# A 64-expert MoE kernel: the queue of weight loads, the first casts and the split of the low parts between VectorE and GpSimd

## Chip, cores and metric

One core of one Trainium2 chip runs the whole program. The metric is the device time of one execution in microseconds (us); less is better. Times of single instructions come from one profiled execution.

## What is computed

One layer of an encoder for 512 tokens of width 1024: a token mixer, then a mixture of experts. The part around the change is the second half:

```
h = rmsnorm(x, g_ffn) * (1 + sc2) + sh2
y = swiglu(h, ws_gate, ws_up, ws_down)              # shared expert
for each of 64 experts e:                           # 8 experts per token, width 256
    tok = tokens routed to e
    y[tok] += w * (silu(h[tok] @ we_gate[e]) * (h[tok] @ we_up[e])) @ we_down[e]
out = rmsnorm(x + gt2 * y, g_final)
```

Every expert has 1 MB each of gate, up and down weights in float32, and each is read once. An expert with more than 128 tokens gets a further block; two such overflow blocks are always provided for behind the 64 experts.

## The kernel before

Each engine has a program of its own, written out in order, and semaphores tie the programs together. The order of the instructions on an engine is thus that of the source. Over the experts all engines run in *periods*: `period(i, k)` for expert e = 6i + k. Six periods are unrolled, and a loop repeats them.

In period e, TensorE (PE) does in this order: two transposes of the activations of e-1 (line L1996), the transposes of the gathered rows of e+2 (`rows`, L1974), the down product of e-1 (`down`, L2008), the small product that turns a one-hot table into the token slots of e+4 (`slots`, L1963), and the gate and up products of e+1 (`gate_up`, L1988). "A period" below is the time from one `gate_up` to the next.

`gate_up` is done in three passes to keep float32 precision: the weights are split into a rounded high part and a low part, and so are the rows; 24 matmuls per expert form high x high, high x low and low x high. The high part `gu_hi` is a cast on ScalarE (ACT, `high_quarter`, L925), in four quarters of 128x1024. The low part `gu_lo` is weights minus high part, written over the weights: `low_quarter`, on VectorE (DVE, L1474) for three quarters and on GpSimd (POOL, through `lo_part`, L648) for the fourth. `gate_up(n)` waits for both, by `dve_elo` and `pool_elo`.

VectorE does in period e: the copy of the transposed activations (L1486), the activations (L1479, L1482), the low part of the rows (`rows_low`, L1466 twice), the one-hot table of e+4 (`one_hot`, L1445), two low quarters of e+2, the output of e-1 (`y_out`, L1493 and L1494), the indices of e+4 (`indices`, L1454 and L1461), and the third low quarter. GpSimd does: the gather of the rows of e+4 (L711), which waits for those indices, the scatter of the output of e-1 (L719), and its low quarter of e+2.

The DMA queue of SyncE (SP) loads the weights. There are three buffers (`RING`). `w_expert(e, k, reused)` waits on `pe_gu` until the gate and up products of e-3 are done, requests gate and up of e (L536), waits on `pe_dn` until the down product of e-3 is done, and requests down of e (L539). SP works in order, so the gate request of the next expert stands behind this second wait.

Ahead of the loop over the experts stand the output projection (L1886), the transposes of the normed tokens (`h2_transposes`, L1867), the router (L1876), the shared expert (`shared_products`, L1897; `shared_down`, L1913), the choice of experts on VectorE (L1333 to L1388), and the first slots, indices and gathers. The shared expert's three weight matrices are counted by one semaphore, `s_wsh`. Its down weights go to `wd[2]`, and are requested (L572) behind a wait for the last normed tokens (`dve_h2r`).

Of the kernel before, what the change touches and what calls it, by code (L numbers as in the profile page):

```python
# [120 lines left out]
def build(nc, x, c, w_ada, b_ada, g_mix, w_in, b_gate, rpb, w_pa, w_pb, w_o, g_ffn, w_router, e_bias,  # L121
# [7 lines left out]
    with ExitStack() as ctx:  # L129
# [3 lines left out]
        def sem(name):  # L133
            return ctx.enter_context(nc.semaphore(name))
# [176 lines left out]
        s_wsh = sem("s_wsh")  # L311
        s_wr = sem("s_wr")
        s_gfin = sem("s_gfin")
        s_wgu = [sem(f"s_wgu_{i}") for i in range(4)]
        s_wd = [sem(f"s_wd_{i}") for i in range(4)]
        s_xn = [sem(f"s_xn_{i}") for i in range(2)]
        s_gather = [sem(f"s_gather_{i}") for i in range(4)]
        s_scatter = [sem(f"s_scatter_{i}") for i in range(4)]
        s_pair = [[sem(f"s_pair_{i}_{j}") for j in range(PBUF)] for i in range(3)]
        s_out = sem("s_out")  # L320

# [64 lines left out]
        dve_ysh = sem("dve_ysh")  # L386
        dve_zx = sem("dve_zx")
        s_md = sem("s_md")
        s_mrow = sem("s_mrow")
        dve_h2r = sem("dve_h2r")  # L390
        act_ehi = sem("act_ehi")
# [63 lines left out]
        def _(sp):  # L455
# [113 lines left out]

            sp.wait_ge(pe_wo, 2 * NT)  # L570
            sp.wait_ge(dve_u, 4 * NT)
            sp.dma_start(wd[2], ws_down[0].rearrange("(k p) f -> p k f", p=P)).then_inc(s_wsh, 16)  # L572
            w_down(0, 0)
            sp.dma_start(gfin[:], g_final.partition_broadcast(P)).then_inc(s_gfin, 16)
            w_down(1, 1)

            sp.wait_ge(pe_sh, 4)
            w_gate_up(2, 2)
            sp.wait_ge(pe_sh, 4 + 2 * NT)
            w_down(2, 2)  # L580
            with sp.Fori(1, NE // RING) as i:
                for k in range(RING):
                    w_expert(RING * i + k, k, RING * i + k - 2)
            w_expert(NE - 1, 0, NE - 3)

            sp.wait_ge(dve_list, 1)
            for k in range(OVF):
                e = sp.value_load(ovlist[0:1, k:k + 1], min_val=0, max_val=NE - 1)
                w_expert(e, k + 1, NE - 2 + k)
# [35 lines left out]
        def _(pool):  # L625
# [96 lines left out]
            def low_quarter(n, s, b, q):  # L722

                return lo_part(quarters(gu_lo[s])[:, :, q], quarters(gu_full[s])[:, :, q], quarters(gu_hi[b])[:, :, q],
                               act_ehi, QUARTERS * n + q + 1, pool_elo if q == QUARTERS - 1 else pool_part)

            def period(i, k):
                e = TURN * i + k
                if not isinstance(e, int) or e + AHEAD < NE + OVF:
                    gather(e + AHEAD, (k + AHEAD) % RING)  # L730
                if not isinstance(e, int) or e:
                    scatter(e - 1, (k - 1) % RING)
                low_quarter(e + 2, (k + 2) % RING, k % 2, QUARTERS - 1)

            for q in range(QUARTERS):
                low_quarter(0, 0, 0, q)
            low_quarter(1, 1, 1, QUARTERS - 1)
            for i in range(2):
                pool.wait_ge(s_xn[i], 32)
            for e in range(AHEAD):  # L740
# [13 lines left out]
            with pool.If(passes > 1):  # L754
                with pool.Fori(0, passes - 1) as i:
                    for k in range(OVF):
                        scatter(NE + 2 * i + k, k + 1)
                        gather(NE + 2 * i + 2 + k, k + 1)
                    for k in range(OVF):
                        low_quarter(NE + 2 * i + 2 + k, k + 1, k, QUARTERS - 1)  # L760
# [6 lines left out]
        def _(act):  # L767
# [124 lines left out]
            for n in range(NT):  # L892
                if n:
                    h2_out(n - 1)
                act.wait_ge(dve_u, 4 * n + 4)
                sum_squares(x2[:, n, :], xs[:, n, :], n, act_ss)
                act.wait_ge(dve_var, 2 + n)
                act.activation(rt[:, n:n + 1], var[:, n:n + 1], ACT.Sqrt).then_inc(act_sd, 1)
            h2_out(NT - 1)

            act.wait_ge(pe_rt, 1)
# [19 lines left out]
            def high_quarter(n, s, b, q, loads):  # L921

                if q == 0:
                    act.wait_ge(s_wgu[s], 32 * loads)
                act.copy(quarters(gu_hi[b])[:, :, q], quarters(gu_full[s])[:, :, q]).then_inc(act_ehi, 1)  # L925

            def tanh(n, b):
                act.wait_ge(pe_gu, n + 1)
# [20 lines left out]
                        y_out(e - 1, (k - 1) % RING, e - 1,  # L949
                              None if isinstance(e, int) and e <= RING else 16 * (2 * i + (k - 1) // RING))  # L950

            for q in range(QUARTERS):
                high_quarter(0, 0, 0, q, 1)
            for q in range(QUARTERS):
                high_quarter(1, 1, 1, q, 1)
            for b in range(2):
                rows_high(b, b)
                shared_out(4 * b)
# [40 lines left out]
        def _(dve):  # L999
# [502 lines left out]
            def period(i, k):  # L1502
                e = TURN * i + k
                first = isinstance(e, int) and e == 0
                ahead = not isinstance(e, int) or e + AHEAD < NE + OVF
                if not first:
                    act_transposed(e - 1, (k - 1) % 2)
                activations(e, k % 2)
                rows_low(e + 2, k % 2)
                if isinstance(e, int) and NE - AHEAD <= e < NE + OVF - AHEAD:  # L1510
                    j = e + AHEAD - NE
                    one_hot(e + AHEAD, k, dve.value_load(ovlist[0:1, j:j + 1], min_val=0, max_val=NE - 1),
                            dve.value_load(ovlist[0:1, 32 + j:33 + j], min_val=0, max_val=3))
                elif ahead:
                    one_hot(e + AHEAD, k, e + AHEAD, None)
                for q in range(QUARTERS - 2):
                    low_quarter(e + 2, (k + 2) % RING, k % 2, q)
                if not first:
                    y_out(e - 1, (k - 1) % RING, e - 1,
                          None if isinstance(e, int) and e <= RING else 16 * (2 * i + (k - 1) // RING))  # L1520
                if ahead:
                    indices(e + AHEAD, (k + AHEAD) % RING, k % 2, e + AHEAD, 16 * (2 * i + (k + AHEAD) // RING))
                low_quarter(e + 2, (k + 2) % RING, k % 2, QUARTERS - 2).then_inc(dve_elo, 1)
                if isinstance(e, int) and e < NT:

# [24 lines left out]
            shared_out(5)  # L1550
            shared_out(7)
            overflow_list()
            for q in range(QUARTERS - 1):
                ins = low_quarter(1, 1, 1, q)
            ins.then_inc(dve_elo, 1)
            for k in range(TURN):
# [9 lines left out]
            def overflow_pass(i, more):  # L1566

                if more:
                    ahead = [overflow_block(2 * i + 2 + k) for k in range(OVF)]
                    for k in range(OVF):  # L1570
                        one_hot(NE + 2 * i + 2 + k, k, *ahead[k])
                activations(NE + 2 * i, 0)
                act_transposed(NE + 2 * i, 0)
                activations(NE + 2 * i + 1, 1)
                for k in range(OVF):
                    if k:
                        act_transposed(NE + 2 * i + k, k)
                    y_out(NE + 2 * i + k, k + 1, NE + k, i * 16 + NE // RING * 16)
                    if more:

                        dve.wait_ge(dve_y, NE + 2 * i + k + 1)
                        dve.wait_ge(act_y, NE + 2 * i + k + 1)
                        indices(NE + 2 * i + 2 + k, k + 1, k, NE + k, i * 16 + (NE // RING + 1) * 16)
                if more:
                    for k in range(OVF):
                        for q in range(QUARTERS - 1):
# [36 lines left out]
        def _(pe):  # L1623
# [276 lines left out]
                    mm.then_inc(pe_sh, 1)  # L1900


            pe.wait_ge(s_wsh, 48)
            shared_products(0, 0, 0, KD, 0, NT - 1)
            h2_transposes(NT - 1)
            router(NT - 1)
# [128 lines left out]
            slots(2, 2, 2)  # L2035

            pe.wait_ge(dve_sh, 2)
            rows(0, 0, 16)
            slots(3, 3, 3)
            shared_down(0)  # L2040
# [76 lines left out]
```

## Time and profile before

| | us |
|---|---|
| median of 3 runs | 1430.46 (1428.02 to 1431.44) |
| the profiled execution, its own time | 1438.87 |
| its span (first to last instruction) | 1437.1 |
| PE busy in the span | 1280.5 (89%) |
| VectorE busy | 842.4 (59%) |
| ScalarE busy | 551.5 (38%) |
| GpSimd busy | 478.4 (33%) |

The granted TensorE clock averages 0.957 of full speed. Times in the rows below count from the start of the span. Busy shares say which engine has much to do; what sets the time at one place is read from the waits and from the chain of work.

### The profile page before, as it was taken

The numbers are of one execution on the slowest core, as the hardware profiler recorded it, in microseconds if no ns is written. First come the engines' busy times: TensorE is split into PE (matmuls) and PEld (weight loads), VectorE is DVE, ScalarE is ACT, GpSimd is POOL, SyncE is SP. The second block draws the span as 40 slices with busy tenths as digits, with TensorE's granted clock in tenths as the row PEclk, the third lists the DMA queues.
The fourth block names the chain that finished last, engine by engine and source line by source line (L and its number), as shares of the span: only waits on it lengthen the run. The fifth ranks groups of instructions, "written<-read, shape, count | busy, mean of one in ns | idle before, by whom it ended". The sixth has DMA issues, their size and how long they took to land.

```text
span 1437.1 us, 16722 instructions
## 1 busy us (share of the span) xinstructions
PE 1280.5 (89%) x5462; PEld 888.1 (62%) x5463; DVE 842.4 (59%) x1503; ACT 551.5 (38%) x856; POOL 478.4 (33%) x326
## 2 busy tenths in 40 slices
PE   1999999999999978688999999999999999989756
PEld 1778787777764444366666666676666666666522
DVE  8446303433533335477777777777778777776327
ACT  3332223433310110334545555555555545544311
POOL 1334443235430000423433344344433343343200
PEclk8899999999999997899999999999999999999878
DMA  9767332122152412247888887888889889888368
GB/s 350 229 221 261 119 88 60 45 81 83 45 196 96 206 56 83 85 189 296 325 326 321 316 319 310 322 322 315 321 313 352 314 334 361 320 325 309 147 222 307
DMA packets 118096, 333.72 MB, mean 232 GB/s; under 512 B 18691, under 2 KB 67362, under 8 KB 89250
## 3 DMA queue, kind: packets, MB, share of 16 engines
q1 hardware_dynamic: 97936, 299.48, 55.7%
q0 software_dynamic: 19008, 33.60, 6.6%
q8 instruction: 27, 0.44, 0.1%
q10 hardware_dynamic: 1106, 0.05, 0.0%
q14 instruction: 19, 0.16, 0.0%
HBM read 328.82 MB, written 39.90 MB: 257 GB/s over the span
## 4 chain that ended last, share of the span: by engine, by line
PE 44%; DMA 12%; DVE 10%; issue 4%; ACT 4%; POOL 2%; SPq 1%; DVEq 0%; ACTq 0%; POOLq 0%
PE bank L1988 17%; DMA arena<-in_we_up 9%; PE bank L2008 8%; DVE arena L1445 4%; PE bank L1886 3%; PE bank L1974 3%; PE bank L1691 2%; PE bank L1849 2%; DMA arena<-pair_dram 2%; ACT gu_hi L925 2%; DVE gu_lo L1474 1%; PE bank L1897 1%; PE bank L1913 1%; PE bank L1963 1%; PE bank L1803 1%
## 5 line engine op out<-in xcount | busy, mean ns | idle before, releaser
L925 ACT CAST gu_hi<-arena 128x1024 fp32r<-128x1024 f32 x264 | 262.5, 1045 | 163.9 <-DMA arena<-in_we_up 163.7
L1474 DVE TENSOR_TENSOR gu_lo<-arena,gu_hi 128x1024 fp32r<-128x1024 f32 x195 | 235.0, 1233 | 91.4 <-ACT gu_hi L925 91.3
L2008 PE MATMUL bank<-arena 128*128 128x512 f32 x528 | 245.1, 608 | 20.7 <-DVE arena L1486 20.6
L711 POOL DMA_INDIRECT arena<-xn_dram,idx_t x66 | 83.9, 1271 | 425.8 <-DVE idx_t L1461 413.6
L648 POOL TENSOR_TENSOR gu_lo<-arena,gu_hi 128x1024 fp32r<-128x1024 f32 x69 | 164.3, 2383 | 167.8 <-ACT gu_hi L925 166.2
L1988 PE MATMUL bank<-gu_hi,rows_h 128*128 128x512 f32 x528 | 214.3, 406 | 6.6 <-POOL gu_lo L648 3.1
L1988 PE MATMUL bank<-gu_hi,rows_l 128*128 128x512 f32 x528 | 209.3, 396 | 0.0
L1988 PE MATMUL bank<-gu_lo,rows_h 128*128 128x512 f32 x528 | 208.6, 395 | 0.0
L648 POOL TENSOR_TENSOR w_lo<-arena,w_hi 128x1024 fp32r<-128x1024 f32 x46 | 119.9, 2608 | 223.4 <-ACT w_hi L795 223.4
L2008 PEld LDWEIGHTS bank<-arena 128*128 128x128 f32 x528 | 97.2, 194 | 122.6 <-issue 100.6
L1691 PE MATMUL bank<-h_hi,w_hi 128*128 128x512 f32 x368 | 149.3, 406 | 3.1 <-POOL w_lo L648 2.9
L1691 PE MATMUL bank<-h_hi,w_lo 128*128 128x512 f32 x368 | 146.3, 398 | 0.0
L1691 PE MATMUL bank<-h_lo,w_hi 128*128 128x512 f32 x368 | 146.2, 397 | 0.0
L1988 PEld LDWEIGHTS bank<-gu_hi,rows_h 128*128 128x128 f32 x528 | 100.6, 191 | 29.4 <-issue 7.0
L1988 PEld LDWEIGHTS bank<-gu_hi,rows_l 128*128 128x128 f32 x528 | 100.7, 191 | 21.7
L1988 PEld LDWEIGHTS bank<-gu_lo,rows_h 128*128 128x128 f32 x528 | 100.8, 191 | 19.4 <-issue 0.2
L1466 DVE TENSOR_TENSOR rows_l<-bank,rows_h 128x512 fp32r<-128x512 f32 x132 | 84.9, 685 | 25.8 <-ACT rows_h L918 25.6
L795 ACT CAST w_hi<-arena 128x1024 fp32r<-128x1024 f32 x46 | 48.0, 1044 | 135.1 <-DMA arena<-in_w_in 135.1
L1445 DVE TENSOR_TENSOR arena<-arena,posm 128x512 bf16<-128x512 f32 (+1 forms) x66 | 96.0, 1455 | 2.0 <-issue 2.0
L918 ACT CAST rows_h<-bank 128x512 fp32r<-128x512 f32 x132 | 70.9, 589 | 59.8 <-PE bank L1974 59.8
L719 POOL DMA_INDIRECT pair_dram<-arena,idx_r x66 | 67.2, 1018 | 57.1 <-DVE arena L1494 38.5
L1691 PEld LDWEIGHTS bank<-h_hi,w_hi 128*128 128x128 f32 x368 | 69.7, 189 | 22.7 <-POOL w_lo L648 5.3
(278 smaller groups left out, 1616.9 us busy)
## 6 DMA issues: line engine op xcount, KB each, us to landing
arena<-in_we_gate SPq DMA_DIRECT2D x66, 1024.0 KB, 7.2
arena<-in_we_up SPq DMA_DIRECT2D x66, 1024.0 KB, 10.0
arena<-in_we_down SPq DMA_DIRECT2D x66, 1024.0 KB, 5.4
arena<-in_w_ada SPq DMA_DIRECT2D x24, 1024.0 KB, 7.1
arena<-in_w_in SPq DMA_DIRECT2D x46, 512.0 KB, 4.2
arena<-pair_dram SPq DMA_DIRECT2D x4, 2048.0 KB, 17.1
arena<-pair_dram SPq DMA_DIRECT2D x8, 1024.0 KB, 15.3
arena<-in_w_o SPq DMA_DIRECT2D x1, 4096.0 KB, 15.8
```

Of the source, the lines that this page charges most:

```text
L648: pool.tensor_tensor(lo, full, hi.bitcast(F32), ALU.subtract).then_inc(done, 1)
L711: pool.indirect_dma_start(xg[k], None, xn_dram, bass.IndirectOffsetOnAxis(ap=idx_t[:, k, :], axis=0), bounds_check=last_token, oob_is_err= ...
L719: pool.indirect_dma_start(pair_dram, bass.IndirectOffsetOnAxis(ap=idx_r[:, k, :], axis=0), ysb[k], None, bounds_check=last_pair, oob_is_er ...
L795: act.copy(w_hi[u % WSLOTS], w_full[u % WSLOTS]).then_inc(act_whi, 1)
L918: act.copy(rows_h[b][:, 4 * h:4 * h + 4, :], bank[h][:, :].rearrange("p (k s) -> p k s", k=4)).then_inc(act_ht, 1)
L925: act.copy(quarters(gu_hi[b])[:, :, q], quarters(gu_full[s])[:, :, q]).then_inc(act_ehi, 1)
L1445: dve.tensor_tensor(onehot[k % 2], ids, place, ALU.is_equal).then_inc(dve_oh, 1)
L1466: ins = dve.tensor_tensor(rows_l[b][:, 4 * h:4 * h + 4, :], bank[h][:, :].rearrange("p (k s) -> p k s", k=4), rows_h[b][:, 4 * h:4 * h + 4 ...
L1474: return dve.tensor_tensor(quarters(gu_lo[s])[:, :, q], quarters(gu_full[s])[:, :, q], quarters(gu_hi[b])[:, :, q].bitcast(F32), ALU.subtract)
L1691: mm = pe.matmul(ps_proj[u % 2][:, :], w[u % WSLOTS][:, P * k:P * k + P], h[:, k, :], start=(i == 0), stop=(i == 3 * KD - 1))
L1988: mm = pe.matmul(bank[2 + b][:, :], h[b][:, j, :], w[:, :, j, :], start=(j == 0 and i == 0), stop=(j == KD - 1 and i == 2))
L2008: mm = pe.matmul(bank[4 + i][:, :], aT[b][:, j, :], wd[s][:, j, 512 * i:512 * i + 512], start=(j == 0), stop=(j == 1))
```

## The change

Four things are changed.

1. SP's queue. `w_gate_up_next(e, k)` and `w_down_next(e, k)` have the waits of before, one each, and stand in another order: the gate and up request of expert e comes ahead of the down request of e-1. The last experts and the two overflow blocks follow the same pattern.
2. The shared expert's down weights get a semaphore of their own, `s_wsd`. The shared gate and up products wait for the gate and up weights alone; the down weights are waited for ahead of `rows(0)`.
3. ScalarE casts experts 0 and 1 ahead of `h2_out(NT - 1)`, the copy of the last transposed tokens, and no longer behind the shared expert's tanh.
4. GpSimd takes two of the four low quarters of every expert (2 and 3), VectorE two (0 and 1). In VectorE's period `one_hot` moves ahead of `rows_low`, one low quarter stands ahead of `y_out` and one behind `indices`.

The diff, cut to its core:

```
@@ sync
-            sp.dma_start(wd[2], ws_down[0].rearrange("(k p) f -> p k f", p=P)).then_inc(s_wsh, 16)
+            sp.dma_start(wd[2], ws_down[0].rearrange("(k p) f -> p k f", p=P)).then_inc(s_wsd, 16)
...
             sp.wait_ge(pe_sh, 4)
             w_gate_up(2, 2)
+            def w_gate_up_next(e, k):
+                sp.wait_ge(pe_gu, e - 2)
+                w_gate_up(e, k)
+            def w_down_next(e, k):
+                sp.wait_ge(pe_dn, e - 2)
+                w_down(e, k)
+            w_gate_up_next(3, 0)
             sp.wait_ge(pe_sh, 4 + 2 * NT)
             w_down(2, 2)
+            w_gate_up_next(4, 1)
+            w_down_next(3, 0)
+            w_gate_up_next(5, 2)
+            w_down_next(4, 1)
-            with sp.Fori(1, NE // RING) as i:
+            with sp.Fori(2, NE // RING) as i:
                 for k in range(RING):
-                    w_expert(RING * i + k, k, RING * i + k - 2)
-            w_expert(NE - 1, 0, NE - 3)
+                    w_gate_up_next(RING * i + k, k)
+                    w_down_next(RING * i + k - 1, (k - 1) % RING)
...
@@ gpsimd, period
-                low_quarter(e + 2, (k + 2) % RING, k % 2, QUARTERS - 1)
+                for q in range(2, QUARTERS):
+                    low_quarter(e + 2, (k + 2) % RING, k % 2, q)
@@ scalar
+            for n in range(2):
+                for q in range(QUARTERS):
+                    high_quarter(n, n, n, q, 1)
             h2_out(NT - 1)
...
-            for q in range(QUARTERS):
-                high_quarter(0, 0, 0, q, 1)
-            for q in range(QUARTERS):
-                high_quarter(1, 1, 1, q, 1)
@@ vector, period
                 activations(e, k % 2)
-                rows_low(e + 2, k % 2)
...
-                for q in range(QUARTERS - 2):
-                    low_quarter(e + 2, (k + 2) % RING, k % 2, q)
+                rows_low(e + 2, k % 2)
+                low_quarter(e + 2, (k + 2) % RING, k % 2, 0)
...
-                low_quarter(e + 2, (k + 2) % RING, k % 2, QUARTERS - 2).then_inc(dve_elo, 1)
+                low_quarter(e + 2, (k + 2) % RING, k % 2, 1).then_inc(dve_elo, 1)
@@ tensor
-            pe.wait_ge(s_wsh, 48)
+            pe.wait_ge(s_wsh, 32)
...
             pe.wait_ge(dve_sh, 2)
+            pe.wait_ge(s_wsd, 16)
             rows(0, 0, 16)
```

On SyncE, from the requests of expert 2 on, before (L536 is a gate or up request, L539 a down request; ISA, REGISTER_ALU and the branch are the sequencer's):

```order
L536 DMA arena<-in_we_gate 128x2048
L536 DMA arena<-in_we_up 128x2048
L539 DMA arena<-in_we_down 128x2048
L581 UNCONDITIONAL_BRANCH
L581 ISA
L536 ISA
L536 DMA arena<-in_we_gate 128x2048
L536 DMA arena<-in_we_up 128x2048
L539 DMA arena<-in_we_down 128x2048
```

In the changed program (L537 and L540) the rows from the same place are:

```order
L537 DMA arena<-in_we_gate 128x2048
L537 DMA arena<-in_we_up 128x2048
L537 DMA arena<-in_we_gate 128x2048
L537 DMA arena<-in_we_up 128x2048
L540 DMA arena<-in_we_down 128x2048
L537 DMA arena<-in_we_gate 128x2048
L537 DMA arena<-in_we_up 128x2048
L540 DMA arena<-in_we_down 128x2048
```

The kinds alternate as before, but each down request is now that of the expert before the gate and up requests ahead of it.

On VectorE, in a period of the loop, from the second activation (L1482) to the output (L1493), before:

```order
L1482 TENSOR_TENSOR arena<-arena,bank 128x256
L1465 ISA
L1466 TENSOR_TENSOR rows_l_64<-bank,rows_h_62 128x512
L1465 REGISTER_ALU
L1466 TENSOR_TENSOR rows_l_64<-bank,rows_h_62 128x512
L1445 ISA
L1445 TENSOR_TENSOR arena<-arena,posm 128x512
L1473 REGISTER_ALU
L1474 TENSOR_TENSOR gu_lo_57<-arena,gu_hi_60 128x2x512
L1473 REGISTER_ALU
L1474 TENSOR_TENSOR gu_lo_57<-arena,gu_hi_60 128x2x512
L1493 ISA
```

In the changed program (L1510 the activation, L1473 the one-hot table, L1494 the rows' low part, L1502 the low quarter, L1521 the output):

```order
L1510 TENSOR_TENSOR arena<-arena,bank 128x256
L1473 ISA
L1473 TENSOR_TENSOR arena<-arena,posm 128x512
L1493 ISA
L1494 TENSOR_TENSOR rows_l_64<-bank,rows_h_62 128x512
L1493 REGISTER_ALU
L1494 TENSOR_TENSOR rows_l_64<-bank,rows_h_62 128x512
L1501 REGISTER_ALU
L1502 TENSOR_TENSOR gu_lo_57<-arena,gu_hi_60 128x2x512
L1521 ISA
```

The one-hot table moved ahead of the rows, and of the low quarters ahead of the output one is left. Behind the indices one follows, before and now.

On ScalarE, between the last tokens' root (L898) and the first gathered rows (L918), before:

```order
L898 ACTIVATE rt<-var 128x1
L889 COPY arena<-bank 128x4x128
L902 ACT_TABLE_LOAD
L902 ACTIVATE arena<-bank 128x256
L907 ACTIVATE arena<-bank 128x512 x2
L925 CAST gu_hi_60<-arena 128x2x512 x4
L925 CAST gu_hi_61<-arena 128x2x512 x4
L918 CAST rows_h_62<-bank 128x512 x2
```

And in the changed program (L926 the root, L932 the casts, L917 the copy of `h2_out`):

```order
L926 ACTIVATE rt<-var 128x1
L932 CAST gu_hi_60<-arena 128x2x512 x4
L932 CAST gu_hi_61<-arena 128x2x512 x4
L917 COPY arena<-bank 128x4x128
L940 ACT_TABLE_LOAD
L940 ACTIVATE arena<-bank 128x256
L945 ACTIVATE arena<-bank 128x512 x2
L956 CAST rows_h_62<-bank 128x512 x2
```

The eight casts moved from behind the shared expert's tanh (L907) to ahead of the copy that the last tokens' transposes wait for.

## Rows read from the trace of the kernel before

**Rows 1.** One window: length; PE, PEld, DVE, ACT, POOL busy; clock; DMA share, GB/s.

```profile
614.00:1328.00 714.00, 671.78 (x2885) 468.89 (x2885) 529.80 (x823) 368.06 (x498) 288.58 (x185) 0.99 0.83 317
```

**Rows 2.** Chain of work that ended last: start, us, what.

```profile
614.86 5.69 PE bank L1988 x24
...
1031.93 5.57 PE bank L1988 x24
...
1042.09 0.33 SPq L539
...
1317.64 5.74 PE bank L1988 x24
```

**Rows 3.** Waits, 614 to 1328 us: who for whom, us in total, times, longest.

```profile
ACT gu_hi L925 <- DMA arena<-in_we_up: 154.8, 57, 4.9
...
PE bank L1963 <- DVE arena L1445: 25.4, 25, 2.6
```

**Rows 4.** DMA issues, 614 to 1328 us; the last figure is us to landing.

```profile
arena<-in_we_up SPq DMA_DIRECT2D x62, 1024.0 KB, 9.9
arena<-in_we_down SPq DMA_DIRECT2D x62, 1024.0 KB, 5.4
```

**Rows 5.** Timeline of VectorE, 1257 to 1271 us: start, us, instruction, idle before.

```profile
1257.71 4.62 DVE L1474 TENSOR_TENSOR gu_lo<-arena,gu_hi 128x1024 fp32r<-128x1024 f32 x2 [1.61 <-ACT gu_hi L925]
...
1263.28 0.15 DVE L1461 TENSOR_SCALAR idx_t<-info 128x1 uint32 x1
...
1268.48 0.42 DVE L1482 TENSOR_TENSOR arena<-arena,bank 128x256 f32<-128x256 f32 x1
1269.21 1.29 DVE L1466 TENSOR_TENSOR rows_l<-bank,rows_h 128x512 fp32r<-128x512 f32 x2 [0.30 <-ACT rows_h L918]
```

**Rows 6.** Timeline of GpSimd, 1257 to 1270 us.

```profile
1257.76 2.36 POOL L648 TENSOR_TENSOR gu_lo<-arena,gu_hi 128x1024 fp32r<-128x1024 f32 x1
1264.23 1.28 POOL L711 DMA_INDIRECT arena<-xn_dram,idx_t  x1 [4.12 <-DVE idx_t L1461]
1265.82 1.01 POOL L719 DMA_INDIRECT pair_dram<-arena,idx_r  x1 [0.30 <-issue]
1266.86 2.39 POOL L648 TENSOR_TENSOR gu_lo<-arena,gu_hi 128x1024 fp32r<-128x1024 f32 x1
```

**Rows 7.** Timeline of GpSimd, 575 to 600 us.

```profile
576.41 12.50 POOL L648 TENSOR_TENSOR gu_lo<-arena,gu_hi 128x1024 fp32r<-128x1024 f32 x5 [166.21 <-ACT gu_hi L925]
589.09 1.26 POOL L711 DMA_INDIRECT arena<-xn_dram,idx_t  x1 [0.18 <-issue]
```

**Rows 8.** Timeline of VectorE at 533 us, and 574 to 585 us.

```profile
533.05 1.22 DVE L1322 TENSOR_TENSOR arena<-arena 128x1024 f32<-128x1024 f32 x1
...
575.08 0.15 DVE L1461 TENSOR_SCALAR idx_t<-info 128x1 uint32<-128x1 f32 x1
...
576.52 2.80 DVE L1445 TENSOR_TENSOR arena<-arena,posm 128x512 bf16<-128x512 f32 x1
...
583.12 0.69 DVE L1423 TENSOR_TENSOR arena<-arena,bank 128x512 f32<-128x512 f32 x1
```

**Rows 9.** Timeline of PE, ahead of the experts.

```profile
540.32 8.48 PE L1897 MATMUL bank<-arena 128*128 128x384 f32 x16 [10.98 <-DMA arena<-in_ws_down]
...
593.78 1.95 PE L1974 MATMUL bank<-ident,arena 128*128 128x128 f32 x8 [11.70 <-DMA arena<-xn_dram,idx_t]
```

**Rows 10.** Timeline of ScalarE, ahead of the experts and at their end.

```profile
530.46 0.20 ACT L898 ACTIVATE rt<-var 128x1 f32<-128x1 f32 x1 [0.22 <-DVE var L1057]
...
549.72 0.58 ACT L889 COPY arena<-bank 128x512 f32<-128x512 f32 x1 [19.06 <-PE bank L1867]
...
575.29 7.66 ACT L925 CAST gu_hi<-arena 128x1024 fp32r<-128x1024 f32 x8
...
1341.18 1.99 ACT L925 CAST gu_hi<-arena 128x1024 fp32r<-128x1024 f32 x2 [5.27 <-DMA arena<-in_we_up]
```

**Rows 11.** Chain at the end of the experts.

```profile
1346.86 6.26 PE bank L2008 x8
```

More of the change, by code:

```diff
@@ L313, in build @@
         s_gfin = sem("s_gfin")
-        s_wgu = [sem(f"s_wgu_{i}") for i in range(4)]
-        s_wd = [sem(f"s_wd_{i}") for i in range(4)]
+        s_wgu = [sem(f"s_wgu_{i}") for i in range(RING)]
+        s_wd = [sem(f"s_wd_{i}") for i in range(RING)]
         s_xn = [sem(f"s_xn_{i}") for i in range(2)]
-        s_gather = [sem(f"s_gather_{i}") for i in range(4)]
-        s_scatter = [sem(f"s_scatter_{i}") for i in range(4)]
+        s_gather = [sem(f"s_gather_{i}") for i in range(RING)]
+        s_scatter = [sem(f"s_scatter_{i}") for i in range(RING)]
         s_pair = [[sem(f"s_pair_{i}_{j}") for j in range(PBUF)] for i in range(3)]
@@ L388, in build @@
         s_md = sem("s_md")
+        s_wsd = sem("s_wsd")
         s_mrow = sem("s_mrow")
@@ L578, in _ @@
             w_gate_up(2, 2)
+            def w_gate_up_next(e, k):
[5 more added lines that the diff above has]
+            w_gate_up_next(3, 0)
             sp.wait_ge(pe_sh, 4 + 2 * NT)
             w_down(2, 2)
-            with sp.Fori(1, NE // RING) as i:
+            w_gate_up_next(4, 1)
[3 more added lines that the diff above has]
+            with sp.Fori(2, NE // RING) as i:
                 for k in range(RING):
-                    w_expert(RING * i + k, k, RING * i + k - 2)
-            w_expert(NE - 1, 0, NE - 3)
+                    w_gate_up_next(RING * i + k, k)
+                    w_down_next(RING * i + k - 1, (k - 1) % RING)
+            w_gate_up_next(NE - 1, 0)
+            w_down_next(NE - 2, 2)
             sp.wait_ge(dve_list, 1)
-            for k in range(OVF):
-                e = sp.value_load(ovlist[0:1, k:k + 1], min_val=0, max_val=NE - 1)
-                w_expert(e, k + 1, NE - 2 + k)
+            e0, e1 = [sp.value_load(ovlist[0:1, k:k + 1], min_val=0, max_val=NE - 1) for k in range(OVF)]
+            sp.wait_ge(pe_gu, NE - 2)
+            w_gate_up(e0, 1)
+            w_down_next(NE - 1, 0)
+            sp.wait_ge(pe_gu, NE - 1)
+            w_gate_up(e1, 2)
+            sp.wait_ge(pe_dn, NE - 2)
+            w_down(e0, 1)
+            sp.wait_ge(pe_dn, NE - 1)
+            w_down(e1, 2)
             passes = sp.value_load(ovlist[0:1, 65:66], min_val=0, max_val=16)
@@ L732, in period @@
                     scatter(e - 1, (k - 1) % RING)
-                low_quarter(e + 2, (k + 2) % RING, k % 2, QUARTERS - 1)
+                for q in range(2, QUARTERS):
+                    low_quarter(e + 2, (k + 2) % RING, k % 2, q)
             for q in range(QUARTERS):
                 low_quarter(0, 0, 0, q)
-            low_quarter(1, 1, 1, QUARTERS - 1)
+            for q in range(2, QUARTERS):
+                low_quarter(1, 1, 1, q)
             for i in range(2):
@@ L759, in _ @@
                     for k in range(OVF):
-                        low_quarter(NE + 2 * i + 2 + k, k + 1, k, QUARTERS - 1)
+                        for q in range(2, QUARTERS):
+                            low_quarter(NE + 2 * i + 2 + k, k + 1, k, q)
             with pool.If(passes > 0):
@@ L898, in _, with high_quarter @@
                 act.activation(rt[:, n:n + 1], var[:, n:n + 1], ACT.Sqrt).then_inc(act_sd, 1)
+            def high_quarter(n, s, b, q, loads):
+                if q == 0:
+                    act.wait_ge(s_wgu[s], 32 * loads)
+                act.copy(quarters(gu_hi[b])[:, :, q], quarters(gu_full[s])[:, :, q]).then_inc(act_ehi, 1)
+            for n in range(2):
+                for q in range(QUARTERS):
+                    high_quarter(n, n, n, q, 1)
             h2_out(NT - 1)
@@ L919, in rows_high @@
                              bank[h][:, :].rearrange("p (k s) -> p k s", k=4)).then_inc(act_ht, 1)
[L921 to L925, printed above, removed]
             def tanh(n, b):
@@ L1552, in _ @@
             overflow_list()
-            for q in range(QUARTERS - 1):
+            for q in range(2):
                 ins = low_quarter(1, 1, 1, q)
@@ L1585, in overflow_pass @@
                     for k in range(OVF):
-                        for q in range(QUARTERS - 1):
+                        for q in range(2):
                             ins = low_quarter(NE + 2 * i + 2 + k, k + 1, k, q)
```

## The prediction

> **What bounds the kernel now.** I read the window over the experts first, then the chain of work, the waits, the DMA issues, and at last the timelines of the engines at the places where the chain turns. The window [rows 1] shows an almost full PE, 671.8 of 714 us busy, at a clock of 0.99; GpSimd has 288.6, VectorE 529.8. The chain [rows 2] gives the pace: `gate_up` starts at 614.86 for expert 0 and at 1317.64 for expert 62, so 62 periods take 702.8 us, 11.33 each. A period in which PE waits for nothing is there too: from `gate_up` at 1031.93 to the end of `down` at 1042.1, plus 0.1 for the slots, 10.2. So about 1.1 us of a period is waiting or its overlap, and 62 of these are 70 us: that is all that the experts' loop has to give.
>
> Who waits for whom [rows 3]: 57 times the first cast of an expert waited for the up weights, 154.8 us in all, 2.7 each. ScalarE is not the bound, but the low parts, VectorE's output and GpSimd's gather stand behind that cast. PE itself waited 25 times, 25.4 us, for the one-hot table. The up weights land 9.9 us after their request, a down request 5.4 after its own [rows 4]: gate and up are requested right behind a down load, at 1042.1 [rows 2], half a period after the gate-up products that freed the buffer.
>
> Ahead of the experts two waits of PE stand on the chain [rows 9]: 11.0 us for the shared expert's down weights, which the next products don't read, and 11.7 us for the first gather. That gather is late because GpSimd has five low quarters in front of it, 576.41 to 588.91 [rows 7], while its index is ready at 575.2 [rows 8].
>
> **A rule of contention, from the rows.** A VectorE instruction that reads two SBUF operands does not run while GpSimd subtracts. At 1257.71 VectorE issues two low quarters, at 1257.76 GpSimd one; GpSimd takes its 2.36 and ends at 1260.12, and the pair ends at 1262.33 [rows 5, 6]. With a quarter at 1.22 (the pair's second one, and L1322 with the same width takes 1.22 [rows 8]), the first ended at 1261.2, 1.1 after GpSimd. So does the one-hot table, 2.80 long at 576.52 [rows 8], beside GpSimd's first subtract of 576.41. GpSimd pays back: its five take 12.50 where 5 x 2.36 is 11.8, and two one-hot tables fell in between (the second is like the first), so 0.35 to 0.45 each.
>
> **The change, part by part.**
>
> *Weight requests.* The down request of e-1 goes out at the same event as before; the gate and up request of e moves from the end of `down` to the end of `gate_up`, 4.5 us earlier (10.2 less the 5.6 of `gate_up` [rows 2]). The cast of that expert can't start before the next `gate_up` has freed the high buffer, a period of 10.2 or more after the request. Landing took 9.9 with a down load in front, so I cost the wait for weights at nothing: the cover is the rest of the period, 0.3 us and more. If it is gone, the loss is rival 2.
>
> *Low quarters.* VectorE loses one of 1.22 per period and has room anyway. GpSimd gets one of 2.36. What is late next is GpSimd. I follow it from the end of its second subtract of a period, time 0, taking each step from [rows 5, 6]:
> VectorE's quarter 0, issued meanwhile and held up, ends at 1.1. Output and indices: from 1262.33 to the end of the index at 1263.43, 1.1, so 2.2. Gather starts 0.8 later, 3.0; scatter 1.59 behind it, 4.6; the first subtract 1.04 behind that, 5.65; the second 2.35 later, 8.0; it takes 2.36 and about 0.4 for a one-hot table let in between, 10.75. That is a ring: the period can't be shorter than about 10.7, against PE's 10.2. Does it close? In the period of rows 5 the first subtract runs from 1266.86 to 1269.25 and the activations end at 1268.9, so the one-hot table, now next, is held until 1269.25 and ends at 1269.8; the rows' low part takes 1.29, to 1271.1; the second subtract runs until 1272.1, so quarter 0 is held. It closes, and PE then waits some 0.4 us a period for `pool_elo`. The one-hot table is out by 1269.8, ahead of the slots that follow `down` at 1271.9 (1267.4 + 4.5), so PE's 25.4 us for it go. The ring already contains the gather at 1.28; nothing else on GpSimd is queued. The loop gives 62 x (11.33 - 10.7) = **39 us**.
>
> *Ahead of the experts.* PE goes on to the shared products at once, at about 529.4, and is through by 538 even at its 8.48 us. ScalarE casts from 530.7 (end of the root) for 7.66 us [rows 10], so `h2_out` comes at 538.4, not 549.72: 11.3 earlier. The casts cost 2 us here, since PE's transposes are ready at about 537.4 (below). GpSimd subtracts from 531.8 on, six times, until about 548. That holds VectorE twice: L1322, 1.22 long, ends 2.2 later, at 536.5 instead of 534.3 (hidden under the casts); then the first steps of the choice of experts, at 541.6, meet the remaining three subtracts and lose one length, 2.3. Net 11.3 - 2.3 = **9 us** to the slots of expert 0. From there GpSimd is free: the gather goes out 0.8 behind its index, at 576.0 in the old time instead of 589.1. PE's `rows(0)` then waits for the shared activations, over at 583.8 [rows 8], not for the gather at 593.78 [rows 9]: **10 us**. Casts taken out from 575.29 on [rows 10] gave PE nothing. The down weights of the shared expert have 40 us of cover.
>
> *The end.* The last cast waited until 1341.18, 5.3 us, for weights requested late [rows 10]; the down product behind it took 6.26 [rows 11], against the 4.5 of a normal period's transposes and down together [rows 2]. Both go: 5.3 + 2.8 = **8 us**, 2.8 being 6.26 less some 3.45 of pure down.
>
> Sum: 39 + 9 + 10 + 8 = 66 us. The profiled execution's own 1438.9 becomes 1373. The median of the runs lies 8.4 below it, so I forecast 1430.5 - 66 = **1364 us**.
>
> **Bounds of what no row shows.** Two subtracts back to back with VectorE's work between are seen only in rows 7: between 0.3 and 0.5 per let-in instruction, so 10.6 to 10.8 for the ring, 33 to 45 us. Which of the one-input steps in the choice of experts GpSimd holds up isn't shown: from 0 (11 us gained) to three lengths of 2.36 (4 us gained); I take one length. The end: 5 to 9.
>
> **The rivals.**
>
> 1. *PE-bound.* If quarter 0 slips in ahead of the second subtract, the ring opens by some 1 us and PE's 10.2 holds: 62 x 1.13 = 70 for the loop, 97 in all, 1333 us. For: VectorE's rows' low part ends only 1 us inside the second subtract. Against: any delay pushes it back into the ring, which then keeps itself.
>
> 2. *Transfers bound.* DMA share is 0.83 of 11.33 [rows 1], 9.4 us of transfers in a period; in 10.7 that is 88%. If up weights still land late, because gathers and scatters now run beside them, casts wait as before and the loop stays near 11.2: 8 + 27, so 1395. For: 0.3 us of margin by the worst count. Against: the down load no longer stands in front.
> By the Trainium skill, "DMA: Bandwidth & Descriptors", Specifications, HBM gives a core about 358 GB/s; an estimate from it is 10.0 us for the 3.6 MB of a period, which would leave 0.7 us. Rows 1 have 317 GB/s at a share of 0.83, so 382 at full share, and do not show that limit as a ceiling.
>
> 3. *Slower: GpSimd keeps the port over both subtracts.* Then the one-hot table waits for the second, and behind it come the rows' low part and quarter 0 before the output: 0.5 + 1.3 + 1.1 to quarter 0's end instead of 1.1, and the ring is 10.75 + 1.8 - 0.4 = 12.1. The loop loses 62 x 0.8 = 48, the rest gains 27: about 20 us slower, 1450. It decides from a period of 11.8 on. Against it: in rows 7 and 8 the one-hot table ended between GpSimd's subtracts.
> The Trainium skill, "SBUF — State Buffer", SBUF: two separate sides, calls the port an exclusive lock that the first to start holds for its whole instruction, so not for two; at 1257.7 the trace has VectorE 0.05 first and GpSimd served, so near ties can go GpSimd's way.
>
> 4. *Only the loop does not move, or part of it:* between 2 and no change.
>
> **How the numbers follow.** The ring as computed: 0.55 (1350 to 1382). PE-bound: 0.12. Transfers: 0.18. Slower: 0.10. Little moved: 0.05. The range of 8 in 10 takes the ring, most of rival 2 and the near part of rival 1: 1340 to 1402. What this measurement can tell from no change is about 0.3%, 4 us. Faster: 0.55 + 0.12 + 0.18 and part of the last, 0.87; within: 0.03; slower: 0.10.
>
> **What would show it.** Right: 62 periods at 10.6 to 10.8; casts no longer waiting for `in_we_up`; PE's `gate_up` waiting for GpSimd's `gu_lo` in most periods, 0.2 to 0.6 each; one-hot tables and quarter 0 lengthened on VectorE; expert 0's `gate_up` at about 596. Wrong: casts still waiting (rival 2); no wait for `gu_lo` (rival 1); one-hot tables over 4 us long (rival 3); the choice of experts longer by more than 3 us, or its PE products slowed.

## The result, and the profile after

| | before | after |
|---|---|---|
| median of 4 runs each, us | 1430.95 (1428.02 to 1434.21) | 1448.63 (1443.2 to 1450.82) |
| profiled execution, own time / span | 1438.87 / 1437.1 | 1443.2 / 1441.4 |
| granted clock | 0.957 | 0.978 |
| VectorE / GpSimd busy, us | 842.4 / 478.4 | 912.9 / 630.4 |

The ratio is 1.0117 (95% interval 1.0081 to 1.0154): the change makes the kernel **1.2% slower**, where 1364 us had been forecast. The profiled execution of after is the fastest of its four and that of before lies above its own median, so the two spans differ by only 4.3 us; that is the difference the traces can explain.

Where the spans differ is read from the start of three `gate_up` in each trace:

| | before | after | difference so far | of this stretch | forecast |
|---|---|---|---|---|---|
| `gate_up` of expert 0 | 614.86 | 589.40 | -25.5 | -25.5 | -19 |
| `gate_up` of expert 62 | 1317.64 | 1329.37 | +11.7 | +37.2 | -39 |
| end of the span | 1437.1 | 1441.4 | +4.3 | -7.4 | -8 |

Of the first 25.5 us 4.7 are no effect of the change: the root of the last tokens (L898, now L926), ahead of everything that was changed, already comes at 525.76 instead of 530.46 [rows 10]. PE's granted clock from 200 to 400 us is 1.00 in this trace and 0.98 in that of before; over the twelve kernels here that root lies between 525.8 and 533.7 us. From the root on, `gate_up` of expert 0 comes 20.8 us sooner. After:

```profile
525.76 0.20 ACT L926 ACTIVATE rt<-var 128x1 f32<-128x1 f32 x1 [0.22 <-DVE var L1085]
```

The loop gave back more than all the rest won. Its period is 11.94 us over the 62, and 12.03 over experts 20 to 50, against 11.20 there before. The same window as [rows 1], of after:

```profile
614.00:1328.00 714.00, 645.82 (x2737) 444.34 (x2735) 572.48 (x717) 352.69 (x478) 418.89 (x239) 1.00 0.83 305
```

PE has less to do in the same stretch, GpSimd 130 us more, and VectorE 43 us more, although VectorE runs fewer low quarters. The groups of that window (busy us, mean ns | idle before):

```profile
L673 POOL TENSOR_TENSOR gu_lo<-arena,gu_hi 128x1024 fp32r<-128x1024 f32 x120 | 281.7, 2373 | 1.6
...
L1473 DVE TENSOR_TENSOR arena<-arena,posm 128x512 bf16<-128x512 f32 (+1 forms) x60 | 232.9, 3882 | 3.8 <-issue 3.8
```

The one-hot table, 1455 ns on average in the whole program before, takes 3.88 us in this window. The waits from 590 to 1350 us (us in total, times, longest) have no cast that waits for `in_we_up`, where [rows 3] had 154.8 us of it, and PE now waits for the table 57 times:

```profile
POOL arena L736 <- DVE idx_t L1489: 302.8, 61, 25.2
...
PE bank L1990 <- DVE arena L1473: 61.3, 57, 1.4
```

One period closely. GpSimd's two subtracts, each from a timeline of its own window (start, us, instruction, idle before):

```profile
1009.73 2.37 POOL L673 TENSOR_TENSOR gu_lo<-arena,gu_hi 128x1024 fp32r<-128x1024 f32 x1
```

```profile
1012.05 2.36 POOL L673 TENSOR_TENSOR gu_lo<-arena,gu_hi 128x1024 fp32r<-128x1024 f32 x1
...
1019.18 1.29 POOL L736 DMA_INDIRECT arena<-xn_dram,idx_t  x1 [4.78 <-DVE idx_t L1489]
1020.78 1.01 POOL L744 DMA_INDIRECT pair_dram<-arena,idx_r  x1 [0.30 <-issue]
1021.82 2.36 POOL L673 TENSOR_TENSOR gu_lo<-arena,gu_hi 128x1024 fp32r<-128x1024 f32 x1
```

And VectorE beside them:

```profile
1010.53 0.42 DVE L1510 TENSOR_TENSOR arena<-arena,bank 128x256 f32<-128x256 f32 x1
1010.87 4.10 DVE L1473 TENSOR_TENSOR arena<-arena,posm 128x512 bf16<-128x512 f32 x1
1014.89 1.28 DVE L1494 TENSOR_TENSOR rows_l<-bank,rows_h 128x512 fp32r<-128x512 f32 x2
1016.09 1.21 DVE L1502 TENSOR_TENSOR gu_lo<-arena,gu_hi 128x1024 fp32r<-128x1024 f32 x1
...
1018.24 0.16 DVE L1489 TENSOR_SCALAR idx_t<-info 128x1 uint32 x1
```

The table is ready at 1010.87, 1.2 us before the first subtract ends at 1012.10, and yet ends at 1014.97, 0.56 behind the second one (1014.41). Behind it come the rows' low part to 1016.17, quarter 0 to 1017.30, output and index to 1018.40, the gather 0.8 later, the scatter 1.6 behind, the subtract 1.04 behind, and two subtracts of 4.7: 1026.5, one period of 12.1 us. This ring runs through VectorE and GpSimd alone.

The chain of work of that period (start, us, what) shows the loss at another place:

```profile
1003.75 5.73 PE bank L2015 x24
...
1010.87 4.11 DVE arena L1473
1014.98 0.13 issue
1015.11 0.55 PE bank L1990 x4
...
1015.76 5.72 PE bank L2015 x24
```

It goes from `gate_up` over the activations, the table and the slots to the next `gate_up`, and books 4.1 us to the table. A table that starts later would end at the same time: its end is set by GpSimd's second subtract, which the chain does not name, since no semaphore lies between the two.

### The profile page after: what moved, and what is told of

It reads as the page before. It is cut to its first block, busy times and chain, and to the rows that moved or that the text cites. A ratio compares the mean times of both kernels' runs of the same rounds, so it can differ in the third digit from the quotient of the medians.

```text
span 1441.4 us, 16725 instructions
## 1 busy us (share of the span) xinstructions
PE 1280.3 (89%) x5462; PEld 885.0 (61%) x5463; DVE 912.9 (63%) x1438; ACT 551.1 (38%) x856; POOL 630.4 (44%) x391
## 4 chain that ended last, share of the span: by engine, by line
PE 43%; DVE 24%; issue 3%; POOL 3%; DMA 2%; ACT 1%; DVEq 1%; SPq 0%; POOLq 0%; ACTq 0%
PE bank L2015 24%; DVE arena L1473 15%; PE bank L1913 3%; PE bank L1718 2%; PE bank L1990 2%; PE bank L1876 2%; DMA arena<-pair_dram 2%; PE bank L2035 2%; DVE arena L1514 1%; DVE arena L1507 1%; POOL gu_lo L673 1%; PE bank L1924 1%; PE bank L2023 1%; PE bank L1940 1%; PE bank L1830 1%
## 5 line engine op out<-in xcount | busy, mean ns | idle before, releaser
L673 POOL TENSOR_TENSOR gu_lo<-arena,gu_hi 128x1024 fp32r<-128x1024 f32 x134 | 317.5, 2395 | 121.5 <-ACT gu_hi L932 119.9
L932 ACT CAST gu_hi<-arena 128x1024 fp32r<-128x1024 f32 x264 | 262.9, 1050 | 0.0
L2035 PE MATMUL bank<-arena 128*128 128x512 f32 x528 | 240.4, 598 | 5.7 <-DVE arena L1514 5.7
L1473 DVE TENSOR_TENSOR arena<-arena,posm 128x512 bf16<-128x512 f32 (+1 forms) x66 | 238.0, 3607 | 3.8 <-issue 3.8
L1502 DVE TENSOR_TENSOR gu_lo<-arena,gu_hi 128x1024 fp32r<-128x1024 f32 x130 | 166.0, 1277 | 0.3
L2035 PEld LDWEIGHTS bank<-arena 128*128 128x128 f32 x528 | 95.9, 192 | 103.3 <-issue 96.6
L961 ACT ACTIVATE arena<-bank 128x256 f32<-128x256 f32 x66 | 25.3, 383 | 308.7 <-PE bank L2015 308.7
L1514 DVE COPY arena<-bank 128x256 f32<-128x256 f32 x66 | 28.0, 424 | 140.7 <-PE bank L2023 140.7
L1990 PEld LDWEIGHTS bank<-shared,arena 128*128 128x128 bf16 x264 | 23.4, 96 | 117.0 <-issue 107.8
```

The costliest lines, as they stand in the source:

```text
L673: pool.tensor_tensor(lo, full, hi.bitcast(F32), ALU.subtract).then_inc(done, 1)
L1473: dve.tensor_tensor(onehot[k % 2], ids, place, ALU.is_equal).then_inc(dve_oh, 1)
L1502: return dve.tensor_tensor(quarters(gu_lo[s])[:, :, q], quarters(gu_full[s])[:, :, q], quarters(gu_hi[b])[:, :, q].bitcast(F32), ALU.subtract)
L1990: mm = pe.matmul(bank[6][:, 16 * (k % 2):16 * (k % 2) + 9], onehot[k % 2][:, t, :], rhs, start=(t == 0), stop=(t == NT - 1))
L2035: mm = pe.matmul(bank[4 + i][:, :], aT[b][:, j, :], wd[s][:, j, 512 * i:512 * i + 512], start=(j == 0), stop=(j == 1))
```

## The experiments

All are compared with the kernel before, run on the same chip beside them. "Period" is the mean from expert 20 to 50. The diffs are cut to their core.

**One low quarter on GpSimd, the rest of the change kept** (`e1_one_quarter`).

```
@@ gpsimd, period
-                for q in range(2, QUARTERS):
-                    low_quarter(e + 2, (k + 2) % RING, k % 2, q)
+                low_quarter(e + 2, (k + 2) % RING, k % 2, QUARTERS - 1)
@@ vector, period
-                low_quarter(e + 2, (k + 2) % RING, k % 2, 0)
+                for q in range(QUARTERS - 2):
+                    low_quarter(e + 2, (k + 2) % RING, k % 2, q)
```

> The changed kernel with its fourth part undone as to the split alone: GpSimd has one low quarter per expert again, VectorE three; the weight queue, the early casts and the one-hot table ahead of the rows stay. Theory A (a ring: the one-hot table on VectorE is held over both of GpSimd's back-to-back subtracts, and quarter 0, output, index, gather and scatter follow from it): with one subtract the ring is 2.4 us and more shorter, so PE bounds a period at 10.2 to 10.4, and the whole at 1335 to 1355. Rival B (the new order of the weight requests slows the loop): the period stays near 12.0 and the time near 1448. Rival C (late transfers bound it once the ring is open): periods of 11.0 to 11.3, casts waiting for in_we_up, 1385 to 1400.

Measured: 1377.28 us, ratio 0.9604 (0.9572 to 0.9636), period 10.86. The second subtract is worth some 5%, but the time is 22 us above the range expected. The table still starts with GpSimd's subtract and is held by it, GpSimd first, VectorE below:

```profile
1003.61 2.37 POOL L673 TENSOR_TENSOR gu_lo<-arena,gu_hi 128x1024 fp32r<-128x1024 f32 x1
```

```profile
1003.57 2.96 DVE L1471 TENSOR_TENSOR arena<-arena,posm 128x512 bf16<-128x512 f32 x1
```

By the record VectorE is 0.04 us first, and GpSimd is served. The record overlaps the end of VectorE's instruction before by 0.08 us, though, so this row alone does not show who was first; in [rows 5, 6] VectorE had been idle for 1.61 us.

**The parts one at a time.** The new order of requests alone (`e2_queue_alone`), on the kernel before:

```
-                    w_expert(RING * i + k, k, RING * i + k - 2)
+                    w_gate_up_next(RING * i + k, k)
+                    w_down_next(RING * i + k - 1, (k - 1) % RING)
```

> The kernel before with the new order of the weight requests and nothing else. Theory A: the requests were never the fault; the casts stop waiting for the up weights, the period falls from 11.3 to 10.3 to 10.6, and the time to 1370 to 1390. Rival B (the reordered requests delay the down weights or collide with gathers): 1430 or more. Rival C (wait for weights gone but the one-hot table behind the rows still meets GpSimd's subtract in many periods): 10.8 to 11.1, 1400 to 1415.

Measured: 1364.52 us, ratio 0.9515 (0.9483 to 0.9547), period 10.24: PE-bound. In the old order of VectorE the rows' low part, which reads PSUM, runs beside the one subtract (1007.12 to 1009.49), and the table comes behind it, unheld (GpSimd first, VectorE below):

```profile
1007.12 2.37 POOL L672 TENSOR_TENSOR gu_lo<-arena,gu_hi 128x1024 fp32r<-128x1024 f32 x1
```

```profile
1008.80 1.29 DVE L1490 TENSOR_TENSOR rows_l<-bank,rows_h 128x512 fp32r<-128x512 f32 x2 [0.31 <-ACT rows_h L942]
1010.00 0.68 DVE L1469 TENSOR_TENSOR arena<-arena,posm 128x512 bf16<-128x512 f32 x1
```

The split and VectorE's new order alone (`e3_split_alone`): two subtracts on GpSimd, `one_hot` ahead of `rows_low`.

> The kernel before with the split two and two and VectorE's new order in the period, and nothing else. Theory A: the ring holds here too and hides all waits for weights, so the period is 12.0 as in the changed kernel and the time 1430 + 62 x 0.7 = 1470 to 1480. Rival: if the ring only arises when weights come early, the period stays near 11.3 and the time within 10 us of 1430.

Measured: 1474.16 us, ratio 1.0274 (1.0238 to 1.0311), period 12.04: the period of after, so this part alone brings the whole of it.

The shared expert's own semaphore and the earlier casts alone (`e4_prologue_alone`):

> The kernel before with the two edits ahead of the experts alone: the semaphore of its own for the shared down weights, and the casts of experts 0 and 1 ahead of the last copy of tokens. Expected from the changed kernel's trace, where gate_up of expert 0 starts at 589.4 instead of 614.9: 25 us less, 1400 to 1410, the loop's periods at 11.3 as before. Rival: a part of the 25 us was the split's (one low quarter fewer for VectorE ahead of the loop), then 15 to 22 us less.

Measured: 1414.66 us, ratio 0.987 (0.9838 to 0.9903), `gate_up` of expert 0 at 592.98, 21.9 us sooner. Counted from the last tokens' root it is 19.6 us sooner, against 20.8 in after and 21.3 in `e8_no_split` below. So the other 3.6 of after's 25.5 us aren't shown to be the split's: without the split `e8_no_split` gains as much from the root on.

**A gap between the two subtracts** (`e9_second_waits`). After, with one wait *added*:

```
                 low_quarter(e + 2, (k + 2) % RING, k % 2, 2)
+                pool.wait_ge(pool_part, e + 5)
                 low_quarter(e + 2, (k + 2) % RING, k % 2, 3)
```

> The changed kernel, with one wait more on GpSimd: the second subtract of each period waits for the semaphore that the first one raises when it ends. The order of the work is untouched. Theory A (the tie at the boundary goes to GpSimd because its second subtract is already waiting when the first ends, 0.04 to 0.07 us before the recorded end): the wait opens a gap, the table starts in it and takes some 0.7 us beyond the first subtract's end, the second subtract starts 0.7 us later, the period is 10.9 to 11.3 us, and the kernel takes 1375 to 1400 us. Theory B (GpSimd wins the tie however its second subtract comes): the table stays above 4 us, and the period grows by the wait to 12.0 to 12.2 us: 1443 to 1460 us.

Measured: 1376.83 us, ratio 0.9609 (0.9546 to 0.9673), period 10.71. A kernel with one wait more is 5% faster than the same without it. GpSimd and VectorE in one period:

```profile
1016.24 2.38 POOL L673 TENSOR_TENSOR gu_lo<-arena,gu_hi 128x1024 fp32r<-128x1024 f32 x1
1018.77 2.63 POOL L673 TENSOR_TENSOR gu_lo<-arena,gu_hi 128x1024 fp32r<-128x1024 f32 x1 [0.16 <-POOL gu_lo L673]
```

```profile
1018.02 1.16 DVE L1474 TENSOR_TENSOR arena<-arena,posm 128x512 bf16<-128x512 f32 x1
```

The second subtract comes 0.16 us behind the first instead of 0.05 before its recorded end. In the gap the table gets in; it ends at 1019.18, 0.56 behind the first subtract, and the second subtract pays with 0.26. A table was waiting at 57 such gaps and got in at each; the smallest were 0.08 us, at the first five. Of 57 tables between 640 and 1250 us 3 took over 2 us, against 50 of 50 in after (some records are missing). The step that the prediction had expected shows here too: between 640 and 1250 us PE's `gate_up` waits for `gu_lo` of GpSimd 46 times, 18.9 us in all, 0.41 each.

**The table out of the way of both** (`e5_onehot_first`): the `one_hot` block stands at the start of VectorE's period, ahead of `act_transposed`.

> The changed kernel, with VectorE's one-hot table moved to the very start of its period, ahead of the copy of the transposed activations, so that it starts before GpSimd's two subtracts do. Theory A (the period of 12.0 us is the ring: two subtracts that hold VectorE's table, then behind them the rest of the table, the low rows 1.2, a low quarter 1.1, the output half 1.0 and the indices 0.95 before the gather): the table takes about 0.7 us instead of 4.1, the low rows run beside the subtracts, the gather starts some 1.7 us sooner after the second subtract's end, the period is 10.3 to 10.7 us and the kernel takes 1340 to 1370 us. Theory B (two subtracts of 2.4 us per expert on GpSimd are too much in themselves, wherever the table stands): the period stays within 0.3 us of 12.0 and the time at 1435 to 1455 us.

Measured: 1354.09 us, ratio 0.9446 (0.938 to 0.9513), period 10.25. Two subtracts per period are no burden once the table does not stand behind them. The table, and quarter 0, which is held to 1012.93, 1.1 behind the end of the second subtract (1011.85), with nothing of PE waiting for it (GpSimd first):

```profile
1007.15 4.70 POOL L673 TENSOR_TENSOR gu_lo<-arena,gu_hi 128x1024 fp32r<-128x1024 f32 x2
```

```profile
1004.83 0.68 DVE L1473 TENSOR_TENSOR arena<-arena,posm 128x512 bf16<-128x512 f32 x1
...
1010.86 2.07 DVE L1502 TENSOR_TENSOR gu_lo<-arena,gu_hi 128x1024 fp32r<-128x1024 f32 x1
```

**The table behind the rows' low part** (`e10_onehot_behind_rows`): after, with that one line of VectorE's order put back.

> The changed kernel with one line moved back: the low rows ahead of the one-hot table on VectorE, as in the kernel before; two low quarters stay on GpSimd. Theory A (the low rows, which read PSUM, aren't held, and the table is): the low rows run beside the subtracts and the table ends some 0.7 us behind the second subtract, so 1.2 us leave the ring: period 10.8 to 11.0 us, 1370 to 1390 us. Theory B (the order on VectorE doesn't matter, since the subtracts hold off whatever stands there): the low rows are held too, and the period stays at 11.8 to 12.1 us, 1435 to 1450 us.

Measured: 1383.65 us, ratio 0.965 (0.959 to 0.971), period 10.86. The PSUM reader runs beside the subtracts, and the table waits only for the rest of the second. The table is still inside the ring:

```profile
1015.75 1.29 DVE L1494 TENSOR_TENSOR rows_l<-bank,rows_h 128x512 fp32r<-128x512 f32 x2 [0.30 <-ACT rows_h L956]
1016.95 1.32 DVE L1473 TENSOR_TENSOR arena<-arena,posm 128x512 bf16<-128x512 f32 x1
```

**The scatter between the subtracts** (`e6_scatter_between`): GpSimd's order is gather, quarter 2, scatter, quarter 3.

> The changed kernel, with GpSimd's order gather, low quarter, scatter, low quarter in place of gather, scatter, low quarter, low quarter; VectorE's order is untouched. Theory A (the table loses only where the second subtract stands right behind the first): the table gets in while GpSimd issues the scatter (about 1 us), takes at most 2.5 us from its start to its end, and the period falls to about 10.5 us (gather and scatter 2.6, two subtracts 4.75, a low quarter, the output half and the indices 3.1): 1345 to 1370 us. Theory B (GpSimd holds VectorE off for as long as it has any subtract outstanding, or the scatter's issue holds it too): the table stays above 4 us, the period at 11.8 or more, 1435 us or more.

Measured: 1411.77 us, ratio 0.9846 (0.9785 to 0.9908), period 11.30. Neither theory: every other table is held, 25 of the 54 between 640 and 1250 us for 3.3 to 3.5 us. Two periods of GpSimd:

```profile
1012.73 1.01 POOL L744 DMA_INDIRECT pair_dram<-arena,idx_r  x1 [0.17 <-issue]
1013.77 2.37 POOL L673 TENSOR_TENSOR gu_lo<-arena,gu_hi 128x1024 fp32r<-128x1024 f32 x1
...
1024.79 1.43 POOL L744 DMA_INDIRECT pair_dram<-arena,idx_r  x1 [0.17 <-issue]
1026.24 2.38 POOL L673 TENSOR_TENSOR gu_lo<-arena,gu_hi 128x1024 fp32r<-128x1024 f32 x1
```

and of VectorE:

```profile
1013.26 3.44 DVE L1473 TENSOR_TENSOR arena<-arena,posm 128x512 bf16<-128x512 f32 x1
...
1024.66 0.68 DVE L1473 TENSOR_TENSOR arena<-arena,posm 128x512 bf16<-128x512 f32 x1
```

At 1013.26 the scatter is under way: the table is held through it and through the subtract right behind it. At 1024.66 the table comes 0.13 ahead of the scatter: now the scatter takes 1.43 instead of 1.01. Both repeat: where the table starts 0.1 to 0.25 us ahead of the scatter, the scatter takes 1.33 to 1.48. So the issue of an indirect DMA on GpSimd took part in the same contention, which my expectation had only in theory B.

**The change less the split** (`e8_no_split`): parts 1 to 3 on the kernel before.

> The kernel before with the new order of weight requests and with the earlier down weights and casts ahead of the experts, and without the 2 and 2 split and without the table's new place: the change less its last part. Theory A (the three parts are independent: the queue alone took 70 us, the earlier casts alone 20): 1340 to 1350 us, period 10.2 to 10.3 us, the first gate_up at about 591 to 594 us. Theory B (the two good parts overlap, since both take waits for weights away): 1350 to 1362 us, little below the queue's order alone.

Measured: 1347.32 us (1342.84 to 1350.01), ratio 0.9394 (0.9364 to 0.9424), period 10.24, `gate_up` of expert 0 at 590.91. It has the lowest median of all, 6.1% below before; its interval overlaps that of `e5_onehot_first`, so with a fitting order the split neither helps nor hurts measurably. Its window from 614 to 1220 us, columns as in [rows 1]:

```profile
614.00:1220.00 606.00, 604.44 (x2711) 428.33 (x2710) 447.49 (x772) 349.55 (x474) 275.35 (x177) 1.00 0.94 355
```

PE is busy for 604.4 of 606 us.

**One quarter on GpSimd and the table first** (`e7_one_quarter_onehot_first`):

> The changed kernel with one low quarter in place of two on GpSimd (VectorE three), and the one-hot table at the very start of VectorE's period. One low quarter alone gave 1377 us with the table 2.96 us long beside the single subtract. Theory A (that table's 0.6 us per period on TensorE's path was the rest): the table takes 0.7 us, the period is 10.2 to 10.3 us, 1335 to 1350 us. Theory B (three low quarters on VectorE set the period with two fewer places to run them): the period stays at 10.7 or more, 1370 us or more.

Measured: 1354.04 us, ratio 0.9438 (0.9408 to 0.9467), period 10.24. The loop is theory A's: experts 0 to 62 took 672.3 us with the table held by one subtract, and take 645.5. The total missed its range by 4 us, since with the table at the period's start the first five periods, in which VectorE also sums the shared output, are 12.3 us long.

## Why the prediction was wrong, step by step

**The weight requests: right.** No cast waits for the up weights any more, and the order of requests alone brought the period to 10.24, the 10.2 of PE that the prediction read from [rows 2]. Up weights land 9.4 us after their request in after. Transfers (rival 2) bound nothing: in `e8_no_split`, at 10.24 us a period, the DMA share is 0.94 with 355 GB/s, and PE doesn't wait. The estimate in rival 2 from the Trainium skill, "DMA: Bandwidth & Descriptors", Specifications, 10.0 us of transfers per period, lies just below that period; the mean of 355 GB/s agrees with the page's 358, while single slices of that window, 15 us long, reach 396.

**Low quarters, the failed step: "about 0.4 for a one-hot table let in between".** The prediction took from [rows 7, 8] that VectorE gets its turn between two subtracts of GpSimd, made a ring of 10.75 us of it, and gave the other outcome, rival 3, a chance of 0.10. Rival 3 happened: a ring of 12.1 worked out, 12.03 measured. That its 1450 us lie so near the 1448.6 measured is in part chance: it had the loop lose 48 us, where the traces show 37.2 (the first periods are shorter than the ring), and its whole loss of 20 us stands against 17.7 by the medians and 4.3 by the traces. The ring's arithmetic was sound: with a gap in which the table does get in, the period is 10.71, and PE's waits for `gu_lo` are 0.41 us each, 0.4 forecast; without the table in the ring's path PE's 10.2 holds. What failed was the rule taken from [rows 7], whose five subtracts had a table waiting at two boundaries only, and let it in at both. In after, a table was waiting at 56 boundaries between GpSimd's subtracts in the periods of the experts: it got in at two early ones (617.1 and 640.8) and lost at 54.

The Trainium skill, "SBUF — State Buffer", SBUF: two separate sides, has the port pair as an exclusive lock that whichever starts first gets for the whole instruction. The 4.1 us agree with the first half of that; by issue order, though, the table, ready 1.2 us before the boundary, would have gone ahead of the subtract that starts at it; it went so at two boundaries and not at the others, and the measurement decides.

**"The one-hot table is out by 1269.8, ahead of the slots": wrong with it.** PE's wait for the table did not go; it grew from 25 times and 25.4 us to 57 times and 61.3.

**Ahead of the experts: right.** The index of expert 0 comes at 561.3 instead of 575.1; less the 4.7 us that the trace is ahead at the root, that is 9.1 sooner, 9 forecast. The two terms in it both came out smaller: the copy of the last tokens comes 10.0 us sooner and not 11.3, since subtracts held both L1348 and L1350, 3.39 and 3.26 us long, and between that copy and the index 1.0 us is lost and not 2.3, of the choice of experts only one instruction being held, by 0.5 us. The rest of the way to `gate_up` gave 11.7, forecast 10:

```profile
527.03 3.39 DVE L1348 SCALAR_TENSOR_TENSOR arena<-arena,rs 128x1024 f32<-128x1024 f32 x1
530.46 3.26 DVE L1350 TENSOR_TENSOR arena<-arena 128x1024 f32<-128x1024 f32 x1
...
539.90 0.80 DVE L1361 TENSOR_SCALAR arena<-arena 128x256 f32<-128x256 f32 x1 [2.10 <-ACT arena L940]
```

**The end: right as a sum,** 7.4 us for 8, and not in both terms. PE's wait ahead of the late down product (L2008, now L2035) fell from 7.97 to 2.14 us. The product itself, 6.26 us before, still took 5.40, where 3.45 had been forecast.

**The sum.** 19 + 39 + 8 was forecast; the traces give 25.5 - 37.2 + 7.4, and 20.8 in place of 25.5 from the root on. The kernel in which the ring is as forecast, `e9_second_waits`, has 20.2 + 34.2 + 7.2 by its own trace, 61.6 for 66; 1.5 of its 20.2 stand ahead of the root.

**Still open:** why a few boundaries go to VectorE. Over all traces, where VectorE got in without an added gap, GpSimd's next subtract starts 0.03 to 0.05 us before the recorded end of the one before, and where it lost 0.03 to 0.08 us; the two overlap, and no run varied this alone. That an added gap changes the outcome is shown, down to the 0.08 us of five boundaries; whether a smaller one would do isn't.

## What to carry to other kernels

Before giving GpSimd a second instruction right behind a first, list what VectorE has queued at that time. What reads two SBUF operands there waits for both (54 times of 56 here), and the price is not its delay but that of all that follows it in the ring back to GpSimd. Put work that reads PSUM beside the run, and two-operand work ahead of it, or leave a gap. And undo a bundled change part by part: here the new order of requests, worth 70 us alone, was hidden by a part whose removal is worth 101 (1448.6 against 1347.3).

## What was new of the hardware

- A wait added between two subtracts of GpSimd, 0.16 us of idle, took the table beside them from 4.1 to 1.2 us and the kernel from 1448.6 to 1376.8 us.
- The issue of a scatter on GpSimd holds VectorE's two-operand instruction off, and is itself held by one: 1.43 us instead of 1.01. The Trainium skill, "SBUF — State Buffer", Who interferes with whom, has it that a probe saw VectorE's `tensor_copy` stall such a DMA, and `tensor_tensor` not. The table is a `tensor_tensor`, and the row of 1024.79 differs from that; what of the scatter is held isn't shown, and the measurement decides.
- Near ties go to GpSimd's subtract: in the traces of before, `e1_one_quarter`, `e4_prologue_alone` and `e6_scatter_between` VectorE's table or low quarter has the earlier recorded start 62 times, by up to 0.15 us, and was held each time. Mostly 0.08 us of that overlap VectorE's instruction before; in [rows 5, 6] none does, and the lead is 0.05.
